# Dilated attention steps at two in three half tiles, row scale divided out of queries and keys, masks added by VectorE

### Which function is being tuned?

```python
h = rms_norm(x, norm)                       # one scale per row, 1/sqrt(mean(x^2) + EPS)
q, k, v = h @ w_q, h @ w_k, h @ w_v         # three groups of 16 heads of 64
q, k = rope(rms_norm(q)), rope(rms_norm(k)) # one scale per row and head
for g in groups:                            # dilations 1, 4, 16
    s = q_g @ k_g.T * 64 ** -0.5
    s = where(valid_g, s, -inf)
    p_g = exp(s - max(s))                   # the groups are joined by their log denominators
x = x + (sum of p_g @ v_g over the joint denominator) @ w_o
```

### Which lines change?

The steps of a half stand at two of each three hooks (34, 35, 37, 38, ... and 70, 71, 73, ...) instead of eight in a row (38 to 45, 70 to 77); in half 0 the second v chunk is projected after the last q and k chunks. The mask matmuls go, and VectorE adds the mask, scales and takes the maximum in one instruction per bank, written back to PSUM. Queries and keys leave PSUM without the row scale; GpSimd puts the row's own EPS into each head's scale. The row scale for v is made by GpSimd from sums of squares that go to DRAM and come back in B's row order; VectorE's reciprocal square root and TensorE's 16 small matmuls for it go. In stage A, `combine_a` (L1577 to L1592) is run behind the tile split and the next maximum of the tile before, instead of at the head of its own.

```diff
@@ -32,6 +32,7 @@
 TILE = 2048
 RSQRT_SEED = 0x5F3759DF
 MASKED = -1.0e30
+LOWEST = -3.0e38
 LAM_INIT = 0.8 - 0.6 * math.exp(-0.3 * 0)
 
 
@@ -130,6 +131,7 @@
         nw = sb("nw", [P, 4, 16])
         rst = sb("rst", [P, 8])
         rsp = sb("rsp", [P, T])
+        msp = sb("msp", [P, 2, T])
         rqk = sb("rqk", [P, 2, T, 8])
         mx = sb("mx", [P, 8])
         power = sb("power", [P, 1])
@@ -172,7 +174,7 @@
                 tiles.append((4, 512, [(kxn(w, k0, 4, n0, 512), 0, 512)]))
         def wide_tile(w, k0):
             tiles.append((2, 1024, [(kxn(w, k0, 2, 0, 1024), 0, 1024)]))
-        B_ORDER = ([("q", 0), ("k", 0), ("v", 0), ("q", 1), ("k", 1), ("v", 1), ("q", 2), ("k", 2), ("v", 2)],
+        B_ORDER = ([("q", 0), ("k", 0), ("v", 0), ("q", 1), ("k", 1), ("q", 2), ("k", 2), ("v", 1), ("v", 2)],
                    [("q", 0), ("k", 0), ("q", 1), ("k", 1), ("v", 0), ("q", 2), ("k", 2), ("v", 1), ("v", 2)])
         units = [("a", 0, i) for i in range(2)] + [("b", g, i) for i in range(2) for g in range(G3)]
         def unit_weights(u):
@@ -256,6 +258,7 @@
         mem2 = work[:, p_at - 2 * 2 * 512 - 2 * 4 * S:p_at - 2 * 2 * 512].rearrange("p (t d) -> p t d", t=T)
         k2s, v2s = (qk_raw[0], sq), (roped, qk_raw[1])
         mem_keys = [nc.dram_tensor(f"mem_keys{l}", [P, KD * S], F32, kind="Internal").ap() for l in range(L2)]
+        sums = nc.dram_tensor("sums", [T * P], F32, kind="Internal").ap()
         mem_values = [nc.dram_tensor(f"mem_values{l}", [P, T * D], F32, kind="Internal").ap() for l in range(L2)]
         heads_in = take(6 + 2 * G3, 64)
         gbc = heads_in[:, 0:2 + 2 * G3]
@@ -315,9 +318,9 @@
         def heads(ap, d=64):
             return ap.rearrange("p (h d) -> p h d", d=d)
 
-        def settle(eng, ins, name, *key):
-
-            ins.then_inc(*mark(name, key))
+        def settle(eng, ins, name, *key, by=1):
+
+            ins.then_inc(*mark(name, key, by))
             eng.wait_ge(*at(*key))
 
 
@@ -340,9 +343,9 @@
         A_UNITS, A_MEM, A_OUT = 12, 20, 24
         turned_at = {}
         B_PRODUCTS, B_MEM, B_OUT = 36, 44, 48
-        B_STEPS = (38, 70)
-        B_TURNS = {9: (0, 0, 0), 13: (0, 0, 1), 21: (0, 1, 0), 25: (0, 1, 1), 33: (0, 2, 0), 37: (0, 2, 1),
-                   46: (1, 0, 0), 49: (1, 0, 1), 53: (1, 1, 0), 57: (1, 1, 1), 65: (1, 2, 0), 69: (1, 2, 1)}
+        B_SCORES = ((34, 35, 37, 38, 40, 41, 43, 44), (70, 71, 73, 74, 76, 77, 79, 80))
+        B_TURNS = {9: (0, 0, 0), 13: (0, 0, 1), 21: (0, 1, 0), 25: (0, 1, 1), 29: (0, 2, 0), 33: (0, 2, 1),
+                   45: (1, 0, 0), 49: (1, 0, 1), 53: (1, 1, 0), 57: (1, 1, 1), 65: (1, 2, 0), 69: (1, 2, 1)}
         B_MEM_TURNS = {61: 0, 63: 1}
         last_turn = {}
 
@@ -351,9 +354,10 @@
 
         def b_steps(hook):
 
-            half = int(hook >= B_STEPS[1])
-            i = hook - B_STEPS[half]
-            return half, i if 0 <= i < 8 else None, (i - 4) // 2 if i in (4, 6, 8, 10) else None, i - 2 if 2 <= i < 10 else None
+            half = int(hook >= B_SCORES[1][0])
+            at_ = B_SCORES[half]
+            values = [at_[2 * p + 1] + 3 for p in range(4)]
+            return [half] + [x.index(y) if y in x else None for x, y in ((at_, hook), (values, hook), (at_, hook - 2))]
 
         def by_position(ap):
             return ap.rearrange("p (r a) -> p a r", r=4)
@@ -588,9 +592,7 @@
                 for g, keys, col in ((0, slice(0, S), slice(0, S)), (1, mine, slice(S, S + P)), (2, mine, slice(S + P, S + 2 * P))):
                     for h in range(2):
                         r = slice(64 * h, 64 * h + 64)
-                        pe.matmul(ps[:, bank + h, col], b_qkT[g][0][r, p, mine], b_qkT[g][1][r, p, keys], start=g == 0, stop=False)
-                for h in range(2):
-                    ins = pe.matmul(ps[:, bank + h, :], identb[:], maskb[:, 384 + 512 * t:896 + 512 * t], start=False, stop=True)
+                        ins = pe.matmul(ps[:, bank + h, col], b_qkT[g][0][r, p, mine], b_qkT[g][1][r, p, keys], start=True, stop=True)
                 ins.then_inc(*mark("scored", ("b scores", half, i)))
 
             def b_turn_p(half, i):
@@ -636,20 +638,6 @@
                     n = B_MEM_TURNS[hook]
                     turned_at["mem 2", n] = c.tu
                     turn(mem2[:, :, n * 512:(n + 1) * 512], 4, lambda g: [("mem scaled 2",)])
-
-            def split_scales():
-
-                pe.wait_ge(*at("rs", 2))
-                u = turned_at["scales"] = c.tu
-                pe.wait_ge(*at("T free", u - 2))
-                pick = ident[:].rearrange("p (a r) -> p r a", r=4)
-                for t in range(T):
-                    for e in range(2):
-                        for b in range(T):
-                            q0 = 64 * e + 32 * b
-                            ins = pe.matmul(ps[q0:q0 + 32, TB + u % 2, t:t + 1], pick[:, 2 * t + e], rst[:, b:b + 1], start=True, stop=True)
-                ins.then_inc(*mark("transposed", ("T", u)))
-                c.tu += 1
 
             def up_chunk(turned=None, early=None, slot=None, n=0, mid=None):
 
@@ -751,8 +739,6 @@
                 tile(hT[0] if kind == "q" else hT[1], 4 * (n % 2), ACCB, n % 2 == 0, n % 2 == 1,
                      tx[2] if n < 2 else tkv[0] if n < 4 else None, free, (lambda: turn_kv(1)) if n == 1 else None, in_tile)
                 c.ch += n % 2
-                if n == 1:
-                    split_scales()
                 b_hook(2 * n + 1)
             for n in range(B_PRODUCTS, B_PRODUCTS + 4, 2):
                 up_chunk(turned_at["mem 2", 0] if n == B_PRODUCTS else None, None, lambda n_: b_hook(2 * n_ + 1), n, lambda n_: b_hook(2 * n_))
@@ -1064,7 +1050,7 @@
                 if i >= 2 or half:
                     act.wait_ge(*at("T", turned_at["b p", half, i - 2] + 1 if i >= 2 else turned_at["b p", 0, 6 + i] + 1))
                 for h in range(2):
-                    ins = sc.activation(b_pr[i % 2][:, h, :], ps[:, SC + 2 * (i % 2) + h, :], ACT.Exp, scale=SCALE,
+                    ins = sc.activation(b_pr[i % 2][:, h, :], ps[:, SC + 2 * (i % 2) + h, :], ACT.Exp,
                                         bias=b_neg[:, i % 2, h:h + 1], accum_out=b_den[:, i % 2, h:h + 1])
                 ins.then_inc(*mark("exps", ("b exp", half, i)))
 
@@ -1105,16 +1091,15 @@
 
                 if n < B_PRODUCTS:
                     half, kind, g = b_chunk(n)
-                    rs = rsp, ("T free", turned_at["scales"])
                     if kind == "v":
                         if half and g == 0:
                             act.wait_ge(*at("b av", 0, 3))
-                        out_of_acc(CP, lambda tt: b_v[g][:, tt, :], rs)
+                        out_of_acc(CP, lambda tt: b_v[g][:, tt, :], (rsp, ("rsp",)))
                         for tt in range(T):
                             same[("b v", half, g, tt)] = ("acc free", c.ch - 1, tt)
                         return
                     i, s = NA + G3 * half + g, int(kind == "k")
-                    out_of_acc(CP, lambda tt: qk_raw[s][:, tt, :], rs)
+                    out_of_acc(CP, lambda tt: qk_raw[s][:, tt, :])
                     for tt in range(T):
                         act.wait_ge(*at("acc free", c.ch - 1, tt))
                         act.wait_ge(*(at("sq read", i, 0) if s else at("sq read", i - 1, 1)))
@@ -1289,9 +1274,6 @@
                 b_hook(2 * n)
                 if n == 1:
                     turn(KD, hT[1], lambda k: gcol("kv", k), 0, True)
-                    u = turned_at["scales"]
-                    act.wait_ge(*at("T", u))
-                    sc.activation(rsp[:], ps[:, TB + u % 2, 0:T], CP).then_inc(*mark("turned_a", ("T free", u)))
                 if n % 2 and n < B_MEM:
                     b_products(n)
                 b_hook(2 * n + 1)
@@ -1527,14 +1509,11 @@
                 o = 2 * (v % 2)
                 rsqrt(rst[:, o:o + T], st[:, 0:T], T, 1.0 / D, "rs", v)
 
-            def begin(v, rms_early=False):
+            def begin(v):
 
                 x_half(v, 1)
-                if rms_early:
-                    row_rms(v)
-                tick()
-                if not rms_early:
-                    row_rms(v)
+                tick()
+                row_rms(v)
 
             def heads_rms(i, s):
                 for t in range(T):
@@ -1610,8 +1589,14 @@
 
                 bank = SC + 2 * (i % 2)
                 dve.wait_ge(*at("b scores", half, i))
-                settle(dve, vec.tensor_reduce(b_max[:, i % 2], ps[:, bank:bank + 2, :], X, ALU.max), "maxes", "b max", half, i)
-                vec.tensor_scalar(b_neg[:, i % 2], b_max[:, i % 2], -SCALE, None, ALU.mult).then_inc(
+                if half == i == 0:
+                    dve.wait_ge(*at("masks"))
+                seen = maskb[:, 384 + 512 * (i % 2):896 + 512 * (i % 2)]
+                for h in range(2):
+                    ins = vec.tensor_tensor_reduce(ps[:, bank + h, :], ps[:, bank + h, :], seen, SCALE, LOWEST, ALU.add, ALU.max,
```

(31 more changed lines are left out.)

### What does the profiler show before the change?

The page is one execution under the profiler, slowest core; times in us unless marked ns, Lnnn a source line. Parts: engine busy times, 40 slices in busy tenths (PEclk is TensorE's granted clock), DMA queues, the critical chain, the costliest instruction groups (busy, mean ns, idle before and its releaser), DMA issues.

```text
span 1793.8 us, 22861 instructions
## 1 busy us (share of the span) xinstructions
PE 1745.2 (97%) x9365; PEld 1480.7 (83%) x9365; DVE 1104.1 (62%) x1291; ACT 893.6 (50%) x1041; POOL 165.2 (9%) x122
## 2 busy tenths in 40 slices
PE   8989999999989999999999999999999999999997
PEld 6787999978867888999988878888888887888886
DVE  7867655587666754655555776465555667565554
ACT  6564544465555553544455445444445544654442
POOL 1100000011272141000012000100003000000000
PEclk9999999999999999999999999999999999999999
DMA  8435555545523525555564555355555456446551
GB/s 292 164 109 201 184 187 189 188 143 187 187 71 128 177 95 188 166 195 188 187 215 154 186 211 188 118 188 188 188 187 177 161 189 230 144 131 209 188 188 70
DMA packets 160631, 311.07 MB, mean 173 GB/s; under 512 B 5691, under 2 KB 53312, under 8 KB 159760
## 3 DMA queue, kind: packets, MB, share of 16 engines
q1 hardware_dynamic: 158512, 299.33, 50.0%
q0 software_dynamic: 2016, 10.29, 1.5%
HBM read 304.35 MB, written 5.24 MB: 173 GB/s over the span
## 4 chain that ended last, share of the span: by engine, by line
PE 86%; DVE 7%; ACT 4%; issue 2%; DMA 1%; SPq 0%; DVEq 0%; ACTq 0%
PE ps L454 23%; PE ps L456 22%; PE ps L455 22%; PE ps L673 4%; PE ps L674 4%; PE ps L675 4%; PE ps L417 4%; DVE wlo L1465 2%; ACT whi L970 2%; DVE work L1613 1%; PE ps L889 1%; PE ps L905 1%; ACT work L1067 1%; DVE hT_lo L1492 1%; DMA raw<-in_a_w_qkv 1%
## 5 line engine op out<-in xcount | busy, mean ns | idle before, releaser
L1465 DVE TENSOR_TENSOR wlo<-raw,whi 128x2048 fp32r<-128x2048 f32 x279 | 642.7, 2307 | 448.1 <-ACT whi L970 438.9
L454 PE MATMUL ps<-whi,hT_hi 128*128 128x512 f32 x1936 | 765.4, 395 | 7.2 <-DVE hT_lo L1492 2.5
L456 PE MATMUL ps<-whi,hT_lo 128*128 128x512 f32 x1936 | 752.8, 389 | 0.0
L455 PE MATMUL ps<-wlo,hT_hi 128*128 128x512 f32 x1936 | 751.9, 388 | 0.0
L970 ACT ACTIVATE whi<-raw 128x2048 fp32r<-128x2048 f32 x279 | 533.7, 1914 | 364.4 <-PE ps L456 311.7
L454 PEld LDWEIGHTS ps<-whi,hT_hi 128*128 128x128 f32 x1936 | 364.8, 188 | 84.6 <-issue 9.3
L456 PEld LDWEIGHTS ps<-whi,hT_lo 128*128 128x128 f32 x1936 | 364.4, 188 | 76.4
L455 PEld LDWEIGHTS ps<-wlo,hT_hi 128*128 128x128 f32 x1936 | 365.1, 189 | 70.4
L673 PE MATMUL ps<-hT_hi,whi 128*128 128x256 f32 x640 | 183.6, 287 | 0.0
L674 PE MATMUL ps<-hT_lo,whi 128*128 128x256 f32 x640 | 182.1, 285 | 0.0
L675 PE MATMUL ps<-hT_hi,wlo 128*128 128x256 f32 x640 | 182.0, 284 | 0.0
(11 more groups left out here) (200 smaller groups left out, 1086.6 us busy)
## 6 DMA issues: line engine op xcount, KB each, us to landing
raw<-in_w_in SPq DMA_DIRECT2D x46, 1024.0 KB, 5.2
raw<-in_w SPq DMA_DIRECT2D x88, 512.0 KB, 4.6
raw<-in_m_w_up SPq DMA_DIRECT2D x32, 1024.0 KB, 5.3
raw<-in_m_w_down SPq DMA_DIRECT2D x32, 1024.0 KB, 4.8
raw<-in_kv_w SPq DMA_DIRECT2D x24, 1024.0 KB, 5.2
raw<-in_w SPq DMA_DIRECT2D x22, 1024.0 KB, 4.8
raw<-in_b_w_q SPq DMA_DIRECT2D x12, 1024.0 KB, 5.1
raw<-in_a_w_qkv SPq DMA_DIRECT2D x11, 1024.0 KB, 6.3
```

The source lines that it names most:

```text
L454: pe.matmul(acc, xh, wh, start=start and k == 0, stop=False)
L455: pe.matmul(acc, xh, wl, start=False, stop=False)
L456: ins = pe.matmul(acc, xl, wh, start=False, stop=stop and k == kc - 1)
L1465: vec.tensor_tensor(wlo[:, m % SPLIT, :], raw[:, m % RAW, :], whi[:, m % SPLIT, :], ALU.subtract).then_inc(*mark("lo_ready", ("lo", m)))
```

### How long did it take before?

| what | value |
| --- | --- |
| median of 3 runs | 1793.17 us |
| the profiled execution's own time | 1795.79 us |
| its span | 1793.8 us |
| TensorE busy | 1745.2 us (97%) |
| VectorE, ScalarE, GpSimd busy | 1104.1 (62%), 893.6 (50%), 165.2 us (9%) |
| TensorE's share of the chain that ended last | 86% |
| mean granted TensorE clock | 0.991 |
| maximum over a step's two score banks (L1613) | 16 times, 1216 ns each |
| pass over one bank of 128x512 by VectorE, PSUM to SBUF (L1635) | 686 ns |
| DMA issues on GpSimd's queue, from issue to landing | medians 3.1 to 9.3 us |

### Faster or slower?

The kernel now needs 0.63% less time.

The changed kernel takes 1782.8 us (median of 4 runs, 1781.44 to 1783.36) against 1793.31 us: a ratio of 0.9937, 95% interval 0.9924 to 0.9949. It is faster, by about 10.5 us, where 25 had been forecast; 1782.8 lies in the range of 1753 to 1786, but the gain is less than half of the forecast.

A forecast was written before the change was run, and what follows sets the result against it. The prediction took TensorE, busy 97% of the span, to bound the kernel. Masks -7, waits -13, clock -7 and added work +2 summed to -25 us, so 1768 us, range 1753 to 1786.

The forecast's parts named there:

- Masks: Attention steps: removing two mask matmuls per step saves TensorE 0.44 us each, 7.0 us over 16 steps, called certain.
- Waits: TensorE's 17.8 us of waits for ScalarE's copies, VectorE's split and combine_a: about 13 us expected to go.
- combine_a: Stage A: TensorE's 5.6 us wait for combine_a shrinks, as it no longer stands behind a hook's other work.
- Clock: Stretches with these waits: lower granted clock loses about 10 us; shorter waits should give back about 7.
- Row scale: Ahead of the first rotation: two serial DMA hops on GpSimd's queue, charged only 2 us as VectorE splits tiles ahead.
- VectorE's longer maximum: Each attention step: two passes of some 0.7 us replace one of 1.2, adding 0.2 us, off TensorE's path.

### Why was the prediction partly right?

**The main cause.** The respacing of the attention steps, with the order of chunks that goes with it, carries the gain. A half (8 of the 16 heads) has eight steps, which stand at the half tiles of the weights, called hooks. With the steps put back at eight successive hooks and all else changed, the kernel took 1796.9 us, slower than before (1793.7); with only the masks put back on TensorE it took 1782.6, and with only the old row scale 1782.5, as the changed kernel (1782.8). No run had the respacing alone.

Every engine works in program order. Among the steps of half 0, VectorE has two rotations of five passes each (5.6 us), tile splits (2.3 to 2.8 us) and the maxima in one line. A step's maximum waits behind them, its exponentials, shares and transposes wait in turn, and TensorE stands. With four of the five passes of both rotations left out of the kernel before, it fell from 1793.7 to 1784.6 us at the old spacing. In half 1 no rotation stands among the steps; before the longest of its waits (1.77 us), the split of the outputs that TensorE waited for stood behind a tile split of 2.76 us.

In the traces half 0 fell from 235.6 to 226.2 us, and the part from half 1's steps on from 371.3 to 366.3. The respacing gives more tile work between the steps, and it ends half 0's steps before the second rotation: that rotation began at 535.95 us, behind the half's last maximum, where before a maximum at 539.68 us stood behind it and TensorE waited 3.73 us. The step behind the first rotation waited 4.43 us before, 2.91 in the changed kernel and 1.75 with the masks back on TensorE. How the gain divides between room and place isn't shown.

**Masks: the step that failed.** The prediction took 16 times 0.44 us, 7.0 us, as certain, since TensorE is busy 97% of the time. Moving the masks alone, in the kernel before, gave nothing (1795.7 against 1793.7 us), and at the new spacing it gave nothing either (1782.8 with the masks moved, 1782.6 without). The 97% is an average: among the steps TensorE waits for VectorE's order, and what it doesn't do there it waits. With the masks moved alone at the old spacing, the waits for the copied-out and the split outputs grew from 12.2 to 16.5 us. At the new spacing the waits among the steps grew from 5.3 to 8.4 us, the longest of them from 1.8 to 2.9 us, and with that one came a stretch of 6.8 us at half clock, which cost some 2.9 us, as estimated from its slower transposes and products. The term was also too large: from the start of the scores to the second matmul of the tile behind them it is 1.75 us with masks and 1.41 without, 0.34 per step (0.39 where transposes follow). That makes 5.4 to 6.2 us. The 0.44 us was the time from the first mask matmul to the transposes, and leaving the two out saved less than that.

**Waits: right on which names would go, wrong on how much would stay gone.** TensorE's waits for ScalarE's copies of half 0's outputs (8.2 us), for VectorE's split of half 1's (4.0) and for combine_a, VectorE's joining of the shares in stage A (5.6), all left the list, 17.8 us. About 13 were to stay gone; the sum of the list fell by 3.0, from 37.3 to 34.3 us. Among the steps it fell from 13.6 to 8.4 us, and to 5.3 where the masks stayed on TensorE. A name in the list says who came last, not why: the copy by ScalarE had its data 6 us earlier and stood behind exponentials that stood behind a rotation. The prediction did name splits and rotations as what the exponentials queue behind, and that held. But with the first rotation still ahead of a step's maximum, a step pays for it. When that step was put ahead of the rotation, the next one waited instead (3.7 us instead of 2.9) and the time stayed, 1782.6.

**combine_a: wrong.** Its wait of 5.6 us in stage A was to shrink. The trace after has waits of 3.6 and 1.7 us for VectorE's split of turned rows and 1.3 us for a copy by ScalarE near these places, 6.7 us in all, and the clock of that stretch is 0.93 as before. Before, combine_a took only the last 1.8 us of the longest wait (4.7 us, until 94.2 us), behind a rotation and the same split. After, it stands ahead of the rotation, which then runs until 92.2 us, and the split behind it is what TensorE needs next. The trace reaches stage B at 367.9 us against 367.4. This is read from the traces; no run had combine_a alone.

**Clock: nearly right.** About 7 us were to come back. By the trace's record of the clock, outside the last microseconds, the time at the lower of the two levels fell from 23.9 to 13.7 us, worth at most half of the difference, 5.1, and less where TensorE was idle anyway. The 10 us lost before had been read from averages over whole windows, idle time included. The two stretches of stage B that vanished had begun in or right behind waits that vanished; stage A's stayed with its wait.

**Row scale: small, as said.** What was added, two hops of DMA above all, was charged at 2 us. The hops took 9.2 and about 5 us, and held VectorE for 5.4 and TensorE for 1.3; the old row scale costs TensorE 1.1 us more of waits just ahead of it, and with it in the changed kernel the time was 1782.5 against 1782.8, no difference.

**VectorE's longer maximum: right in size.** From the first pass to the next instruction it is 1.43 us (516.35 to 517.78) where the one pass took 1.24 (510.05 to 511.29): 0.2 us, as said. The prediction put it off TensorE's path but in each step's chain, and gave it no term in its sum. It lies in VectorE's line, which sets the pace among the steps; what it costs by itself no run shows.

### What carries over to other kernels?

Before the work of the busiest engine is counted as time, look at what it waits for in that very stretch: where it waits for another engine's order every few steps, work taken from it turns into waiting. Follow a wait past the releaser that the profile names, to the instruction for which that releaser itself stood; moving one step past a rotation only picked the next to wait, while respacing all the steps, or less work in the line that holds them up, shortened the time. When a change has several parts, take each out by itself: here three of four were, and one of them carried the gain.

### What did the runs show of the hardware?

VectorE and GpSimd slow each other. GpSimd's two share passes of a step take 3.10 us at their shortest, and 4.06 us beside a rotation; the rotation's passes of 1024 elements take 1.51 and 1.60 us there and 1.22 us in stage A with GpSimd idle. Where a tile split began during a step's shares, in one case the shares took 3.10 us and the split 2.76 instead of 2.29, in another the shares took 5.02 us and the split 2.29. A pass of 128x8 on GpSimd, 0.27 us at the median, took 2.88 us beside a split. The Trainium skill, SBUF — State Buffer, section Who interferes with whom, states that a VectorE instruction with two SBUF inputs contends with a GpSimd instruction that reads SBUF; the trace agrees, with these numbers, since rotations and splits have both inputs in SBUF.

A store of 1 KB in single elements from 128 partitions landed after 9.2 us, longer than the loads of weight tiles of 1024 KB (medians of 4.8 to 6.5 us) in the same kernel, and about as long as the slowest of GpSimd's other issues (1024 KB, median 9.3 us).
